# Statistics of a convolution three groups behind with four buffers, a gate group in another PSUM bank, and two transposes moved inside attention

**Trace summary.** One profiled execution on the slowest core, in us unless ns is written; L12 is line 12 of the kernel. 1 busy time (PEld: TensorE's weight loads), 2 busy tenths in 40 slices (PEclk: granted clock), 3 DMA queues, 4 the chain that ended last, 5 costly groups with the idle time before them and its releaser, 6 DMA issues.

```text
span 589.6 us, 13055 instructions; the slowest of 8 cores (583.0 to 589.6 us)
## 1 busy us (share of the span) xinstructions
PE 553.4 (94%) x4848; PEld 304.3 (52%) x4848; DVE 242.0 (41%) x411; ACT 354.7 (60%) x469; POOL 167.5 (28%) x180
## 2 busy tenths in 40 slices
PE   1799999999999799999989999999999999999994
PEld 1354444444444344445656666666666666655441
DVE  1576112443456776495412222222222222226665
ACT  2564211211100122692789999999999999966443
POOL 2232000066686955000033333333333333330000
PEclk9999999999999999999999999999999999999998
DMA  8967945230309190005790000000000000032334
GB/s 170 302 209 121 205 93 118 46 63 1 73 8 202 25 195 2 1 1 201 162 255 30 3 2 2 2 1 3 3 1 3 2 2 2 2 109 107 143 147 175
DMA packets 16205, 47.00 MB, mean 80 GB/s; under 512 B 3216, under 2 KB 7312, under 8 KB 14864
## 3 DMA queue, kind: packets, MB, share of 16 engines
q1 hardware_dynamic: 12592, 34.56, 18.1%
q0 software_dynamic: 3264, 11.54, 12.5%
q10 hardware_dynamic: 288, 0.07, 0.1%
HBM read 43.01 MB, written 8.39 MB: 87 GB/s over the span
## 4 chain that ended last, share of the span: by engine, by line
PE 56%; ACT 33%; issue 6%; DMA 3%; DVE 1%; POOL 1%; ACTq 1%; DVEq 0%; POOLq 0%
ACT Eb L415 31%; PE PA L191 23%; PE PA L198 10%; PE PA L342 6%; PE PB L236 5%; PE PB L342 3%; DMA wsl<-w_in 3%; PE PB L302 2%; PE PA L284 1%; PE PA L271 1%; PE PB L271 1%; PE PB L168 1%; ACTq L414 1%; PE PB L242 1%; PE PB L244 1%
## 5 line engine op out<-in xcount | busy, mean ns | idle before, releaser
L415 ACT ACTIVATE Eb<-PA 128x1024 bf16<-128x1024 f32 x256 | 235.4, 1115 | 15.0 <-PE PA L284 14.7
L302 PE MATMUL PB<-Vg,Eb 128*128 128x129 bf16 x2048 | 160.6, 221 | 2.6 <-issue 2.3
L302 PEld LDWEIGHTS PB<-Vg,Eb 128*128 128x128 bf16 x2048 | 116.3, 98 | 56.5 <-issue 56.3
L191 PE MATMUL PA<-hT,wsl 128*128 128x512 bf16 x640 | 138.3, 379 | 0.1
L284 PE MATMUL PA<-QT,KT 64*128 64x256 bf16 x1024 | 100.9, 271 | 1.6 <-ACT Eb L415 1.1
L191 PEld LDWEIGHTS PA<-hT,wsl 128*128 128x128 bf16 x640 | 62.5, 98 | 75.8 <-issue 0.6
L578 DVE RECIPROCAL small<-PB 128x4 f32<-128x4 f32 x32 | 5.9, 183 | 158.0 <-PE PB L302 158.0
L198 PE MATMUL PA<-wsl,hT 128*128 128x512 bf16 x256 | 59.9, 389 | 5.0 <-DMA wsl<-w_in 3.6
L702 POOL TENSOR_TENSOR at_t<-at_o 128x512 f32<-128x512 f32 x16 | 16.6, 1038 | 151.9 <-DVE at_o L586 151.9
L284 PEld LDWEIGHTS PA<-QT,KT 64*128 64x128 bf16 x1024 | 36.4, 93 | 30.0 <-issue 2.8
L393 ACT ACTIVATE csq<-cT 128x512 bf16<-128x512 f32 x16 | 10.1, 630 | 63.6 <-DVE cT L545 57.0
(11 more groups left out here) (90 smaller groups left out, 510.0 us busy)
## 6 DMA issues: line engine op xcount, KB each, us to landing
xf<-x SPq DMA_DIRECT2D x16, 512.0 KB, 19.6
xr<-x SPq DMA_DIRECT2D x16, 512.0 KB, 8.4
out<-xr SPq DMA_DIRECT2D x15, 512.0 KB, 2.6
wsl<-w_in POOLq DMA_DIRECT2D x7, 1024.0 KB, 12.5
u<-uT SPq DMA_DIRECT2D x32, 64.0 KB, 4.2
QT<-yt SPq DMA_DIRECT2D x16, 128.0 KB, 6.1
KT<-yt SPq DMA_DIRECT2D x16, 128.0 KB, 4.1
wpw<-w_pw POOLq DMA_DIRECT2D x4, 512.0 KB, 15.1
```

What stands on the lines that cost most here:

```text
L191: ins = pe.matmul(PA[:, g % 4, :], lhsT=wsl[:, slot, dt, col * 128:(col + 1) * 128], rhs=hT[:, dt, tc * 512:(tc + 1) * 512], start=(dt == ...
L302: ins = pe.matmul(PB[:, 2 * st + q2, j * 256:j * 256 + 129], lhsT=Eb[:, g % 3, j, kp * 256 + q2 * 128:kp * 256 + (q2 + 1) * 128], rhs=Vg[: ...
L415: act.activation(out=Eb[:, g % 3, :, :], in_=PA[:, 2 * (g % 2):2 * (g % 2) + 2, :], func=AF.Exp, scale=0.125).then_inc(s_e, 1)
```

**Starting point.**

| what | value |
|---|---|
| time before, median of 3 (lowest, highest) | 590.38 us (589.72, 591.41) |
| the profiled execution: its own time, its span on the slowest core | 590.65 us, 589.6 us |
| spans of cores 0 to 7 | 583.0, 588.9, 587.4, 583.7, 584.0, 589.6, 585.5, 586.6 us |
| TensorE busy, ScalarE, VectorE, GpSimd (share of the span) | 94%, 60%, 41%, 28% |
| TensorE waits for GpSimd's `cb`, 2 waits: slowest core (5), core 0 | 4.7 us, 3.2 us |
| the longest of the two waits: core 5, core 0 | 3.5 us, 1.9 us |
| granted clock from 195 to 240 us: cores 1 and 5, the other six | 0.96, 1.00 |
| four issues of the `wpw` load on GpSimd (core 5) | from 200.77 us, 2.61 us |
| first three `cb` casts on GpSimd end (core 5) | 205.29 us (two), 206.63 us |
| TensorE waits put down to issue in attention: core 5, core 0 | 2.3 us, 0.2 us |

**Computes.**

```python
def reference(x, norm_g, w_in, ...):
    h = rmsnorm(x, norm_g)                       # 2048 x 1024
    p = h @ w_in                                 # 2048 x 3584: a_val, a_glu, a_gate, q, k, v, b_gate (512 each)
    # A) convolution branch, 512 channels
    u = a_val * sigmoid(a_glu)
    u = depthwise_conv(u, conv_w, width=31, centred) + conv_b
    u = silu(layernorm(u, ln_g, ln_b))           # mean and variance over the 512 channels
    y_a = (u @ w_pw + b_pw) * silu(a_gate)
    # B) differential attention, 4 heads, q/k 64, v 128
    q, k = rope(q), rope(k)
    w = softmax(q1 @ k1.T / 8) - lam * softmax(q2 @ k2.T / 8)
    y_b = rmsnorm_per_head(w @ v) * head_norm_g * (1 - lam_init) * silu(b_gate)
    y = concat(y_a, y_b)                         # 2048 x 1024
    return rmsnorm(x + y @ w_out, final_norm_g)
```

**Modification.** The statistics matmuls follow the convolution by three groups, and `cb` and `csq` have four buffers each in place of two. The four loads of `w_pw` are issued by GpSimd after the casts of groups 4, 6, 8 and 10, not all ahead of the first cast. The last row tile of the gate's projection is written to bank 0 of PB, and the first pointwise block waits for 15 gate tiles only. The first two `yb_transpose` are made after steps 251 and 253 of the 256 attention steps, and VectorE, not ScalarE, brings these two to `yT`, before it drains the last round. In the last stage each further transpose comes after the output tile, and ScalarE does `fin` ahead of the copy.

```diff
...
     junk, _ = sb("junk", [128, D], BF16)
     thb, _ = sb("thb", [128, 2, 512], F32)
     sb("rope", [128, 5120], BF16)
-    cb, cb_at = sb("cb", [128, 2, 512], BF16)
-    csq, _ = sb("csq", [128, 2, 512], BF16)
+    _, cb_at = sb("cb", [128, 2, 512], BF16)
+    sb("csq", [128, 2, 512], BF16)
     assert off[0] <= 229376, off[0]
     yT = hT
     xf_at = [base + 4096 * i for base in (Z_at, QT_at, KT_at, G_at) for i in range(4)]
...
     rB, _ = sb("rB", [128, 2, 2, 512], F32, at=Z_at + 24576)
     yt, _ = sb("yt", [128, 2, 2, S], BF16, at=G_at)
     cT, _ = sb("cT", [128, NGR, TAU], F32, at=Z_at)
+    cb, _ = sb("cb4", [128, 4, 512], BF16, at=Z_at + 32768)
+    csq, _ = sb("csq4", [128, 4, 512], BF16, at=Z_at + 36864)
     lnv, _ = sb("lnv", [128, 512], F32, at=Z_at + 32768)
     lnr, _ = sb("lnr", [128, 512], F32, at=Z_at + 34816)
     lnn, _ = sb("lnn", [128, 512], F32, at=cb_at)
...
         sem("dve_" + n) for n in ("const", "xn", "hT", "u", "t1", "t2", "wc", "conv", "lnstat", "norm", "ya", "drain",
                                   "red", "res", "out")]
     s_fl, s_hb, s_fg = sem("act_finlast"), sem("dve_halfbias"), sem("dve_gain")
+    s_yd = sem("dve_ybe")
     s_mem, s_rs, s_add, s_cb, s_sq, s_hrs, s_tail = [
         sem("pool_" + n) for n in ("memset", "rs", "rope", "cb", "sq", "hrs", "tail")]
 
...
 
         def stat(g):
             pe.wait_ge(s_cb, g + 1)
-            pe.matmul(PB[:, 2, :], lhsT=phm[:], rhs=cb[:, g % 2, :], start=(g == 0), stop=(g == NGR - 1))
+            pe.matmul(PB[:, 2, :], lhsT=phm[:], rhs=cb[:, g % 4, :], start=(g == 0), stop=(g == NGR - 1))
             pe.wait_ge(s_csq, g + 1)
-            pe.matmul(PB[:, 3, :], lhsT=phm[:], rhs=csq[:, g % 2, :], start=(g == 0),
+            pe.matmul(PB[:, 3, :], lhsT=phm[:], rhs=csq[:, g % 4, :], start=(g == 0),
                       stop=(g == NGR - 1)).then_inc(s_sm, 1)
 
         pe.wait_ge(d_u, 16 * 32)
         pe.wait_ge(s_mem, 2)
         for g in range(NGR):
             conv(g)
-            if g >= 2:
-                stat(g - 2)
+            if g >= 3:
+                stat(g - 3)
+        stat(NGR - 3)
         stat(NGR - 2)
         stat(NGR - 1)
 
         pe.wait_ge(d_w[0], SLAB_VALUE[6])
-        for tt in range(NT):
+        for tt in range(NT - 1):
             tm_group(96 + tt, 0, tt)
+        pe.wait_ge(s_cv, NGR)
+        for dt in range(8):
+            ins = pe.matmul(PB[:, 0, :], lhsT=hT[:, dt, (NT - 1) * 128:], rhs=wsl[:, 0, dt, :], start=(dt == 0),
+                            stop=(dt == 7))
+        ins.then_inc(s_pj, 1)
 
         pe.wait_ge(d_wpw, 64)
-        pe.wait_ge(s_g, 16)
+        pe.wait_ge(s_g, 15)
         pe.wait_ge(s_lv, 2)
         for et in range(4):
             acc = PB if et % 2 else PA
+            if et == 1:
+                pe.wait_ge(s_g, 16)
             if et >= 2:
                 pe.wait_ge(s_ya, 4 * (et - 1))
             for g in range(NGR):
...
         pe.wait_ge(s_ya, 12)
         scores(0)
         scores(1)
-        for g in range(NG_ITERS):
-            if g + 2 < NG_ITERS:
-                scores(g + 2)
-            pv(g)
-
         def yb_transpose(pi):
             b = pi % 2
+            if pi == 0:
+                pe.wait_ge(s_dr, 155)
+                pe.wait_ge(s_tail, 26)
+            if pi == 2:
+                pe.wait_ge(s_tail, 30)
             if pi == 6:
                 pe.wait_ge(s_tail, 32)
-            if pi >= 2:
-                pe.wait_ge(s_ybe, pi - 1)
+            if pi in (2, 3):
+                pe.wait_ge(s_yd, pi - 1)
+            if pi >= 4:
+                pe.wait_ge(s_ybe, pi - 3)
             for tl in range(2):
                 for hh in range(4):
                     ins = pe.transpose(PBb[:, b, (tl * 4 + hh) * 128:(tl * 4 + hh + 1) * 128],
                                        yb[:, pi * 2 + tl, hh * 128:(hh + 1) * 128], identb[:])
             ins.then_inc(s_ybt, 1)
 
+        for g in range(NG_ITERS):
+            if g + 2 < NG_ITERS:
+                scores(g + 2)
+            pv(g)
+            if g in (NG_ITERS - 5, NG_ITERS - 3):
+                yb_transpose((g - NG_ITERS + 5) // 2)
+
         def out_tile(t):
             acc, a = (PB, 2) if t % 3 == 2 else (PA, t % 3 * 2)
-            pe.wait_ge(s_ybe, t // 2 + 1)
+            if t < 4:
+                pe.wait_ge(s_yd, t // 2 + 1)
+            else:
+                pe.wait_ge(s_ybe, t // 2 - 1)
             if t == 0:
                 pe.wait_ge(d_wout, 16)
                 pe.wait_ge(s_e, NG_ITERS)
...
                     ins.then_inc(s_po, 1)
             ins.then_inc(s_po, 1)
 
-        pe.wait_ge(s_dr, 155)
-        pe.wait_ge(s_tail, 30)
-        yb_transpose(0)
-        yb_transpose(1)
-        out_tile(0)
-        for t in range(1, NT):
-            if t + 1 < 8:
-                yb_transpose(t + 1)
+        for t in range(NT):
             out_tile(t)
+            if t + 2 < 8:
+                yb_transpose(t + 2)
 
 
     def prog_act():
...
                            func=AF.Silu).then_inc(s_sga, 1)
         for g in range(NGR):
             act.wait_ge(s_cv, g + 1)
-            if g >= 2:
-                act.wait_ge(s_sm, g - 1)
-            act.activation(out=csq[:, g % 2, :], in_=cT[:, g, :], func=AF.Square).then_inc(s_csq, 1)
+            if g >= 4:
+                act.wait_ge(s_sm, g - 3)
+            act.activation(out=csq[:, g % 4, :], in_=cT[:, g, :], func=AF.Square).then_inc(s_csq, 1)
         act.wait_ge(s_sm, NGR)
         act.activation(out=lnv[:], in_=PB[:, 2, :], func=AF.Square).then_inc(s_la, 1)
         act.wait_ge(s_lv, 1)
...
         act.wait_ge(d_y[1], 256)
         for i in range(NT):
             act.wait_ge(s_pj, 97 + i)
-            act.activation(out=Gt[:, i, :], in_=PA[:, i % 4, :], func=AF.Silu).then_inc(s_g, 1)
+            act.activation(out=Gt[:, i, :], in_=PB[:, 0, :] if i == NT - 1 else PA[:, i % 4, :],
+                           func=AF.Silu).then_inc(s_g, 1)
             act.wait_ge(s_npd, 2 * i + 2)
             act.activation(out=sT[:, i, :], in_=cT[:, i, :], func=AF.Silu, scale=colv[:, LG + i:LG + i + 1],
                            bias=colv[:, LB + i:LB + i + 1]).then_inc(s_sil, 1)
...
             act.activation(out=xr[t][:, 0:512], in_=xr[t][:, 0:512], func=AF.Copy,
                            scale=small[:, RS5 + t:RS5 + t + 1]).then_inc(s_fl, 1)
 
-        yb_copy(0)
-        yb_copy(1)
         for t in range(NT - 1):
+            fin(t)
             if t + 2 < 8:
                 yb_copy(t + 2)
-            fin(t)
         fin_last()
 
 
...
             drain(r)
             if r % 2 == 1:
                 square_sum(r // 2)
+            if r == 30:
+                for pi in range(2):
+                    dve.wait_ge(s_ybt, pi + 1)
+                    dve.tensor_scalar(out=yT[:, 4:8, pi * 256:(pi + 1) * 256].rearrange("p h (t i) -> p t h i", t=2),
+                                      in0=PBb[:, pi, :].rearrange("p (t h i) -> p t h i", t=2, h=4),
+                                      scalar1=small[:, HG:HG + 1], scalar2=None, op0=ALU.mult).then_inc(s_yd, 1)
 
         def acc_of(t):
             return PB[:, 2:4, :] if t % 3 == 2 else PA[:, t % 3 * 2:t % 3 * 2 + 2, :]
...
                     o = yt[:, pb, e, tc * 512:(tc + 1) * 512]
                     i0, i1 = r[:, m % 2, 0, :], r[:, m % 2, 1, :]
                 pool.tensor_tensor(out=o, in0=i0, in1=i1, op=op).then_inc(s_add, 1)
-        pool.wait_ge(s_pj, 96)
-        for j in range(NPH):
-            pool.dma_start(out=wpw[32 * j:32 * j + 32, :, :],
-                           in_=w_pw.rearrange("(g c) e -> c g e", c=32)).then_inc(d_wpw, 16)
         for g in range(NGR):
             pool.wait_ge(s_cv, g + 1)
-            if g >= 2:
-                pool.wait_ge(s_sm, g - 1)
-            pool.tensor_copy(out=cb[:, g % 2, :], in_=cT[:, g, :]).then_inc(s_cb, 1)
+            if g >= 4:
+                pool.wait_ge(s_sm, g - 3)
+            pool.tensor_copy(out=cb[:, g % 4, :], in_=cT[:, g, :]).then_inc(s_cb, 1)
+            if g in (4, 6, 8, 10):
+                j = g // 2 - 2
+                pool.dma_start(out=wpw[32 * j:32 * j + 32, :, :],
+                               in_=w_pw.rearrange("(g c) e -> c g e", c=32)).then_inc(d_wpw, 16)
         pool.wait_ge(s_pw, 4)
         pool.dma_start(out=wout[:], in_=w_out.rearrange("p (ft d) -> p ft d", ft=8)).then_inc(d_wout, 16)
```

**Predicted.** TensorE was taken to set the end, each of its waits counting in full: 3.5 + 1.3 + 0.4 + 1.05 + 2.0 - 0.8 = 7.4 us off the slowest core, to about 583, so 583.7 us, range 581.0 to 587.0.

**Effect.** Run time went down by 1.1%.

The changed kernel takes 584.16 us (median of 5, 583.01 to 585.19), the kernel before 590.38 us. The ratio is 0.9889, with a 95% interval of 0.9867 to 0.9911: 1.1% faster. The profiled execution after took 583.41 us; its slowest core, core 0, spans 582.0 us, where the slowest of before, core 5, spans 589.6 us. The eight cores now span 578.5 to 582.0 us (before 583.0 to 589.6).

What follows compares the result with a forecast made beforehand.

Steps and rivals of the forecast that it cites:

- The first wait for GpSimd's cast: Convolution stage: TensorE's 3.49 us wait for GpSimd's first cast goes entirely, with more lag and loads issued later.
- the clock lost behind it: Convolution, after the first wait: nine matmuls at 3.02 us against 2.11 and two slow statistics matmuls, about 1.3 us, recovered.
- the last wait: Convolution stage: the 1.25 us wait for the last cast shrinks by one pair of statistics matmuls, 0.43 us.
- The reason given, more lag and later loads together: Convolution stage: one more group of lag and later loads bring the first cast before TensorE asks, removing 3.49 us.
- The wait for the last gate tile: Gate stage: TensorE's wait of 1.05 us for the last gate tile goes.
- The gap before the output: Between the last product with V and the first output tile: a transpose and a copy, 2.0 us, go from there.
- The two transposes inside attention: Attention steps of 0.93 us: transposes of about 0.53 us each enter, charged 0.8 us of their 1.06.
- the strongest way to the other side: Issue waits or a clock drop move, and transposes starve exponentials: together eat 9 us, giving 592 us; chance of slower 0.03.
- let every core gain 4.5 us or more: Whole kernel: cores without clock loss, first wait about 1.9 us, gain about 4.5; core 2 goes from 587.4 to about 582.9.

**Why the prediction was right.**

The main cause of the 1.1% is that TensorE, which sets the time, no longer stands still at three places. The convolution stage fell from 41.7 us on six cores and 44.5 on two to 39.3 to 39.6 on all. The gate stage fell from 28.9 to 27.8 us. The gap between the last exponential and the output fell from 2.75 to 0.54 us. With the longer lag, the four buffers and the spread loads of `w_pw` alone the kernel took 0.9947 of the time before, with the transposes inside attention and the new order of the last stage alone 0.9936, with the whole change 0.9889. The tile of the gate's projection in another PSUM bank was not run alone; its gain is read from the stage, which is shorter in all kernels with it (27.8 us) and in none without (28.8 to 28.9). The forecast was 583.7 us, with 581.0 to 587.0 as range; 584.16 us was measured.

- The first wait for GpSimd's cast and the clock lost behind it, 4.8 us on the slowest core, were forecast to go entirely. They went: the matmuls behind take 2.11 us, not 3.02. With the last wait (forecast 0.4 shorter, measured 0.73) and a new wait of 0.49 us for VectorE, the stage gained 4.9 us where 5.2 were forecast. The reason given, more lag and later loads together, was more than was needed on most cores: on cores that had waited 1.95 us, either alone brings the stage under 39.7 us. For cores that had waited 3.49 us no run shows either alone. How many cores are so late differs by profile: two of eight before, none with the whole change, and none either where only the end was changed and the convolution left as it was. So of the 4.9 us on the slowest core, 2.8 come from a kind of core that the profile after does not have. That the change covers it too is seen on one core, with the loads of the last stage held back besides: it was late, had no first wait, and took 38.9 us.
- The wait for the last gate tile was forecast at 1.05 us; the stage got 1.16 us shorter.
- The gap before the output was forecast to lose 2.0 us; it lost 2.2.
- The two transposes inside attention were charged 0.8 us, as TensorE seemed almost full there. They cost 0.41: only the first delayed an exponential, and the second, behind the last scores, cost nothing. This term was too large, by a factor of two.
- What was called the strongest way to the other side, that waits put down to issue move, was real. Attention on the slowest core grew by 1.5 us, 1.1 of it not from transposes. It was not the order of the instructions, as the prediction had it, but their transport: all 66 such stops in the traces have one packet of instructions carried among the bulk loads during the stop or shortly ahead of it, and TensorE goes on 0.95 to 1.63 us after its end. With the loads of the residual rows and of `w_out` held back by 48 steps, the stalls moved from steps 14 and 24 to steps 63 to 82. With the same loads spread over attention, one residual load per 12 steps and `w_out` in eight parts, they vanished and the ratio fell to 0.9803. Whether the change itself made them worse is open. Attention takes 236.8 us before and 238.6 after, as the mean of the eight cores, and 236.9 to 237.9 in the four kernels that have one part of the change; but the stalls differ from core to core by 3 us within one run, and there is one profile of each kernel.
- The forecast took each core's attention as fixed, and so let every core gain 4.5 us or more. Core 0 gained 1.0 us and core 2 8.4, mostly by their stalls (attention 3.6 us longer on the one, 1.4 shorter on the other), and another core than before ends last. That the slowest core came out within 1 us of the number (582.0 us, forecast about 583) is in part luck.
- One gain was not in the sum: the output stage ended 0.8 us sooner. It offset the stalls in part, so the total came out closer than its terms. From the start of the last store's issue to the end of the program went 3.3 us before (core 5) and 2.4 after (core 0). The DMA views of these two stretches differ in one packet. Before, 586.3 to 589.6 us:

```profile
q1 hardware_dynamic: 288, 0.52, 41.5%
q14 instruction: 1, 0.01, 1.5%
...
out<-xr SPq DMA_DIRECT2D x1, 256.0 KB, 3.2
```

After, 579.5 to 582.0 us:

```profile
q1 hardware_dynamic: 288, 0.52, 54.5%
...
out<-xr SPq DMA_DIRECT2D x1, 256.0 KB, 2.4
```

A packet of instructions is carried amid the last store. It is there on all eight cores of the kernel before and of the one with spread loads alone, where the stretch from the store's issue to the end takes 2.85 to 3.6 us. In the other six kernels no core has it before the end, and the stretch takes 2.3 to 2.9 us. The middle values are 3.1 us with the packet and 2.3 without. So the longer store goes with the packet. That the packet causes it is argued from this: it was not moved alone, and which engine's instructions it carries was not traced.

**What to carry to other kernels.**

Look for the waits of the engine that sets the time, and price them on each core: a wait of 1.9 us cost 1.9 us on one core and, once it was 3.5, another 1.3 us of half clock on the next. When two fixes remove the same wait, do not add them up: either was enough where the wait was 1.95 us. Whether the simpler one will do also on the core with the longest wait has to be tried there. An engine that seems full (94% busy) may still take in 1.2 us of small matmuls for 0.4 us, above all behind the last work that another engine waits for. And look at idle time put down to issue in a long unrolled program: if it stands in a stretch where the DMA engines are full, pace the loads. That was worth 0.7 to 0.9% here, for no less work.

**What was not expected of the hardware.**

- TensorE stops in the middle of independent matmuls, which lengthens a step by 0.4 to 3.9 us, while its instructions share the DMA engines with a burst of loads (9.5 MB from 258 to 310 us on core 3). That the packets of the instruction queue in these gaps are TensorE's is inferred: all 66 stops found have exactly one, and TensorE goes on 0.95 to 1.63 us after its end. The stops follow the loads in time (steps 14 and 24, or 63, 73 and 82), and with the loads spread over attention none is left.
- After the stop of 2.48 us on core 3 the granted clock was 0.50 from 291 to 297 us (three steps of 1.52 us in place of 0.92). Not every long stop was followed by this: on core 0 a step of 3.07 us had none behind it. After the wait of 3.49 us in the convolution it was 0.69 on average from 205 to 209 us.
- With one 8 KB packet of instructions amid the last store, the end of the program comes 0.8 us later than without (16 cores against 48). That the packet is the cause is likely and not shown.
